# A hybrid attention layer on eight cores: masks, search rounds, memory products, head values and down products put at other places

## The chip, the cores and the metric

The kernel runs on 8 cores of one Trainium2 chip. All cores run the same program on different data and don't talk to each other: core n gets the window of 1024 tokens that ends with its own block of 128 tokens (zeros ahead of the sequence, masked by a key bias), and writes the output of its own block. The metric is the device time of the slowest core in microseconds. Each core has TensorE (PE), which multiplies matrices and transposes; VectorE (DVE) and ScalarE (ACT), which work on whole tiles; GpSimd (POOL); and SyncE (SP), whose queue issues the transfers between DRAM and the core's memory. Each engine runs its own instructions in order and waits on semaphores for the others.

## The reference, cut to what matters

One layer, with D_MODEL 1024, 1024 tokens, 256 memory tokens and D_FF 2816:

```python
h = RMSNorm(x); [A | B] = split(h @ W_in)
A: gated DeltaNet, 4 heads of 128, chunks of 64 tokens:
   q, k, v = l2norm/silu(causal conv of 4 taps)
   a_mat = strict(kb k^T * gamma);  t_mat = inverse(I + a_mat)
   u = t_mat vb;  w = t_mat (kb exp(decay))
   per chunk: v_new = u - w S;  o = q_dec S + qk v_new;  S = S*last + k_dec^T v_new
   out = rms_norm(o) * silu(z)
B: indexed sparse attention, 8 heads of 64:
   score = sum_h w relu(q_idx k_idx);  sel = top 256 of score
   out = softmax(q k^T - slope*dist over sel) v
x += concat(A, B) @ W_out
m = RMSNorm(mem);  k, v = split(m @ W_xkv)
x += softmax(qnorm(RMSNorm(x) @ W_xq) knorm(k)^T) v @ W_xo      (4 heads of 128)
x += (silu(h @ W_gate) * (h @ W_up)) @ W_down,  h = RMSNorm(x)
```

All is float32, so the kernel splits each operand of its large products in two halves that TensorE can multiply at full speed.

## The kernel before

**Units.** The weights come as a stream of units of 128 x 1024 words (512 KB), in the order of the list UNITS (lines 49 to 65): keys (dk) and indexer queries (iq), a small one, z, values (dv), the twelve convolved channel groups (g, of 128 channels each) with the sparse queries (dq), eight for the memory (mem), then output (wo), cross attention (xq, xo) and feed-forward: per block j of 256 hidden columns four units gu, and two units dn for the down product of the block before. SP loads a unit from DRAM into a raw slot WR (three slots up to the output weights, then sixteen more). ACT copies it rounded to fp32r (line 1382, tile WS half 0), DVE writes the remainder (line 1701, WS half 1): this is a *split*. TensorE multiplies fp32r operands in three passes (helper mm3, lines 826 to 828: low times high, high times low, high times high). The memory units are the exception: no split, plain fp32 matmuls (line 1240) from WR and the transposed memory MT.

**Order of the work.** `make_plan` writes one list of steps by hand, and each engine runs the steps that it has a function for, in that order. `use` adds a unit and then all splits that have a free slot; `splits` adds those alone; `some(n)` adds n rounds. So the place of a step in the plan sets what stands before it in the queue of every engine that takes part.

**The stages.** First come norms, keys and indexer, until the scores of the own 128 tokens against 1024 keys stand in `score`. The 256th largest is then searched bit by bit in 32 *rounds* (line 1490: ACT counts the scores above a candidate and sums them, DVE sets the next bit). Rounds lie between the value units, the unit z and the first convolved units. Then seven *masks* on DVE (lines 1804 to 1830) turn the result into an additive mask. Keys kD and values vD of the sparse attention are stored to DRAM and later loaded back (kD2, vD2). A convolved unit is a product, a copy to `raw` (conv), three taps on DVE and a silu on ACT.

The inverse t_mat of (I + a_mat) is made for the heads' chunks in four *pairs* b (0 to 3), each in parts GDN_PARTS: gate, g, y1, z1, ... z5, two products per doubling of the block size (line 1069), ACT copying Ym and DVE making Tm by predicated copies (lines 1916 and 1927) in between. A gate is a product of a mask matrix with gU (line 1135), whose exponent gives the decay; gU is one tile for each channel ch = b % 2, so POOL refills it for pairs 2 and 3 after pairs 0 and 1 are done (`gates_of`). Between the parts of pairs 0 and 1 stand the remaining g and dq units, taken from the list `between`; between those of pairs 2 and 3 the memory (norm, transposes, eight units) and the scan of the first chunks.

**The scan and the attention.** Chunk c has the steps ks (S times keys, line 1134), v (line 1148: the new values) and s (line 1155: the state's product, which DVE adds at line 1948). Chunks 8 to 15 each take one head h of the sparse attention between these steps: logits (line 1185, two halves), the mask, maximum and exponential (DVE line 1961, ACT line 1585, tile L), eight transposes (line 1199), copies of these into PT (one half by ACT, line 1382, one by DVE), and values (line 1207):

```python
for t in range(TT):
    mm = pe.matmul(ps[:, 5, h * SD:(h + 1) * SD], PT[:, t // 4, (t % 4) * P:(t % 4 + 1) * P],
                   vD2[:, t, h * SD:(h + 1) * SD], start=(t == 0), stop=(t == TT - 1), ...)
```

At the end the sums are inverted and multiplied in, and the result yB (tokens by channels) is transposed to YT for the output product.

**SP's queue.** Loads stand there in order and a load waits until its raw slot is free, so whatever SP waits for holds all that follows. Behind g3's unit SP loads the memory rows (M0, gM), then vD2 (after both stores), the gains, then kD2 (after the memory's transposes, m_tr 4), and then the memory weights from the fourth on.

**Feed-forward.** Per block j: four gu units, ff_act (silu and product), and, while block j+1's units run, the transposes of block j's result (ff_tr, line 1360) into AT, the stationary operand of the units dn, which come right behind block j+1's gu units.

## Time and profile before

| | |
|---|---|
| time, median of 3 runs | 633.94 us (630.52 to 636.08) |
| the profiled execution's own time | 634.26 us |
| its span (core 2, the slowest of 625.1 to 632.5) | 632.5 us |
| PE, busy | 590.8 us, 93% of the span |
| PE's weight loads, beside it | 476.8 us, 75% |
| DVE | 389.4 us, 62% |
| ACT | 344.7 us, 54% |
| POOL | 48.7 us, 8% |
| splits (119): ACT's copy, DVE's remainder | 123.4 us and 144.5 us |
| the chain that ended last | PE 66%, DVE 15%, ACT 13% |
| moved by DMA | 83.96 MB, mean 133 GB/s |

The span runs from the first to the last instruction of one core in one profiled execution; the time is measured by the device and has 1.8 us more around it. A row of an engine says how long it was busy; the waits of PE say what it stood for; a window's row gives the busy time of PE, PE's loads, DVE, ACT and POOL in a stretch, then the clock that TensorE was granted, as a share of full speed, the share of time in which DMA engines were busy, and GB/s.

### The profile page before, as it was taken

How to read it: one execution, taken by the hardware profiler on the slowest of the kernel's cores; microseconds unless marked ns; L12 is line 12 of the kernel's file. 1: busy time of each engine (PE TensorE's matmuls, PEld its weight loads, DVE VectorE, ACT ScalarE, POOL GpSimd, SP SyncE). 2: the span in 40 equal slices, each digit the busy share in tenths (PEclk: the TensorE clock that was granted, in tenths of full speed). 3: DMA queues.
4: the chain of work that ended last, by engine and by line, in shares of the span. 5: the costliest groups of instructions: out<-in, count | busy, mean ns of one | idle time of the engine just before them, and what ended most of it. 6: DMA issues, size and time to landing. Idle time of an engine off the chain costs nothing.

```text
span 632.5 us, 11266 instructions; the slowest of 8 cores (625.1 to 632.5 us)
## 1 busy us (share of the span) xinstructions
PE 590.8 (93%) x4674; PEld 476.8 (75%) x4674; DVE 389.4 (62%) x601; ACT 344.7 (54%) x535; POOL 48.7 (8%) x86
## 2 busy tenths in 40 slices
PE   8999999899979999799898999989999989899997
PEld 6997977699958877677786666567776778687875
DVE  4945537942324579955765523554654767799994
ACT  6834665669736864332645112233434868688882
POOL 8300000000010003000005100011110000000000
PEclk9999999899979999999797999999999999899999
DMA  8834110061072022112219422200080798999940
GB/s 243 292 124 134 59 42 0 35 226 42 1 232 68 33 68 68 34 35 67 68 44 291 167 73 90 75 1 1 7 272 23 235 342 298 310 344 338 312 182 33
DMA packets 21763, 83.96 MB, mean 133 GB/s; under 512 B 2716, under 2 KB 2767, under 8 KB 21200
## 3 DMA queue, kind: packets, MB, share of 16 engines
q1 hardware_dynamic: 21712, 83.24, 40.3%
q8 instruction: 37, 0.61, 0.4%
q14 instruction: 14, 0.11, 0.1%
HBM read 78.51 MB, written 4.72 MB: 132 GB/s over the span
## 4 chain that ended last, share of the span: by engine, by line
PE 66%; DVE 15%; ACT 13%; issue 5%; POOL 1%; POOLq 0%; ACTq 0%; DVEq 0%
PE ps L826 13%; PE ps L828 12%; PE ps L827 12%; PE ps L1069 6%; PE ps L1240 5%; DVE WS L1701 4%; ACT WS L1382 3%; ACT tally L1490 3%; PE ps L968 2%; PE ps L1207 2%; PE ps L1148 2%; PE ps L1199 1%; PE ps L1185 1%; PE ps L1134 1%; PE ps L1155 1%
## 5 line engine op out<-in xcount | busy, mean ns | idle before, releaser
L1701 DVE TENSOR_TENSOR WS<-WR,WS 128x1024 fp32r<-128x1024 f32 (+1 forms) x119 | 144.5, 1230 | 87.9 <-ACT WS L1382 82.7
L1382 ACT ACTIVATE WS<-WR 128x1024 fp32r<-128x1024 f32 (+1 forms) x119 | 123.4, 1053 | 46.2 <-PE ps L828 35.2
L826 PE MATMUL ps<-WS,HS 128*128 128x256 f32 (+1 forms) x288 | 87.3, 303 | 0.7 <-ACT relu L1481 0.7
L828 PE MATMUL ps<-WS,HS 128*128 128x256 f32 (+1 forms) x288 | 85.6, 297 | 0.0
L827 PE MATMUL ps<-WS,HS 128*128 128x256 f32 (+1 forms) x288 | 85.5, 297 | 0.0
L826 PE MATMUL ps<-HS,WS 128*128 128x512 f32 (+2 forms) x176 | 69.6, 395 | 4.6 <-DVE WS L1701 4.6
L828 PE MATMUL ps<-HS,WS 128*128 128x512 f32 (+2 forms) x176 | 66.6, 378 | 0.0
L827 PE MATMUL ps<-HS,WS 128*128 128x512 f32 (+2 forms) x176 | 66.5, 378 | 0.0
L826 PEld LDWEIGHTS ps<-WS,HS 128*128 128x128 f32 x288 | 55.7, 194 | 3.4 <-ACT relu L1481 1.1
L828 PEld LDWEIGHTS ps<-WS,HS 128*128 128x128 f32 x288 | 55.7, 193 | 1.4
L827 PEld LDWEIGHTS ps<-WS,HS 128*128 128x128 f32 x288 | 55.8, 194 | 1.2
L1490 ACT ACTIVATE tally<-score,cand 128x1024 f32<-128x1024 f32 x32 | 36.8, 1149 | 13.8 <-DVE cand L1800 13.3
L826 PEld LDWEIGHTS ps<-HS,WS 128*128 128x128 f32 (+1 forms) x176 | 33.6, 191 | 12.6 <-DVE WS L1701 5.0
L826 PE MATMUL ps<-WS,HO 128*128 128x512 f32 x96 | 38.9, 406 | 0.9 <-DVE HO L1705 0.5
L1382 ACT ACTIVATE Ym<-ps 128x512 f32<-128x512 f32 x20 | 11.9, 593 | 49.4 <-PE ps L1069 49.4
L827 PEld LDWEIGHTS ps<-HS,WS 128*128 128x128 f32 (+1 forms) x176 | 33.8, 192 | 6.5 <-issue 0.5
L828 PEld LDWEIGHTS ps<-HS,WS 128*128 128x128 f32 (+1 forms) x176 | 33.6, 191 | 6.5
L827 PE MATMUL ps<-WS,HO 128*128 128x512 f32 x96 | 37.6, 392 | 0.0
L828 PE MATMUL ps<-WS,HO 128*128 128x512 f32 x96 | 37.6, 391 | 0.0
L1240 PE MATMUL ps<-WR,MT 128*128 128x512 f32 x64 | 31.6, 616 | 0.0
L1069 PEld LDWEIGHTS ps<-Tm,Am 64*64 64x64 f32 x640 | 21.8, 143 | 11.7 <-issue 11.5
L1069 PE MATMUL ps<-Tm,Am 64*64 64x64 f32 x640 | 24.3, 230 | 5.7 <-DVE Tm L1916 3.3
(332 smaller groups left out, 1045.5 us busy)
## 6 DMA issues: line engine op xcount, KB each, us to landing
WR<-weights SPq DMA_DIRECT2D x126, 512.0 KB, 8.5
X<-xw SPq DMA_DIRECT2D x8, 512.0 KB, 10.6
kd_spill<-kD SPq DMA_DIRECT2D x1, 2048.0 KB, 11.9
vd_spill<-vD SPq DMA_DIRECT2D x1, 2048.0 KB, 9.2
vD<-vd_spill SPq DMA_DIRECT2D x1, 2048.0 KB, 13.8
kD<-kd_spill SPq DMA_DIRECT2D x1, 2048.0 KB, 9.5
M<-mem SPq DMA_DIRECT2D x2, 512.0 KB, 6.2
gB<-key_bias SPq DMA_DIRECT2D x1, 512.0 KB, 3.7
```

What stands on the lines that cost most here:

```text
L826: pe.matmul(acc, lhs[1], rhs[0], start=start, stop=False, skip_group_check=True)
L827: pe.matmul(acc, lhs[0], rhs[1], start=False, stop=False, skip_group_check=True)
L828: return pe.matmul(acc, lhs[0], rhs[0], start=False, stop=stop, skip_group_check=True)
L968: mm = pe.matmul(ps[:, 4 + e % 2, :], qI[:, h // 2, h % 2, :], kI[:, part, half * BANK:(half + 1) * BANK], start=(part == 0), stop=(part = ...
L1069: mm = pe.matmul(ps[r, bank, c], lhs[r, c], rhs[r, c], start=True, stop=True)
L1134: mm = pe.matmul(ps[r, 7, v0:v0 + P], both(kT, hl)[:, k0:k0 + CHUNK], S[:, c % 2, h * P:(h + 1) * P], start=(hl == 0), stop=(hl == 1), ski ...
L1148: mm = pe.matmul(ps[r, 6, (2 + hl) * P:(3 + hl) * P], TTm[b][r, ul * CHUNK:(ul + 1) * CHUNK], src, start=(hl == 0), stop=(hl == 1), skip_g ...
L1207: mm = pe.matmul(ps[:, 5, h * SD:(h + 1) * SD], PT[:, t // 4, (t % 4) * P:(t % 4 + 1) * P], vD2[:, t, h * SD:(h + 1) * SD], start=(t == 0) ...
L1240: mm = pe.matmul(ps[:, t, :], MT[:, kk, t * P:(t + 1) * P], WR[raw_slot(n)][:, k * BANK:(k + 1) * BANK], start=(kk == 0), stop=(kk == KT - ...
L1382: return act.activation(dst, src, ACT.Copy, **kw)
L1490: act.activation(tally[:, :], score[:, :], ACT.Sign, bias=cand[:, 0:1].bitcast(F32), scale=-1.0, accum_out=count[:, 0:1]).then_inc(rank_co ...
L1701: dve.tensor_tensor(s[:, 1, 0:cols], WR[raw_slot(n)][:, 0:cols], s[:, 0, 0:cols].bitcast(F32), ALU.subtract).then_inc(lo_made, 1)
```

## The change

What it does, part by part:

- Key transpositions 2 to 4 of the second key half stand inside the value unit dv 0 0, as three steps at tiles 2, 3 and 5 (before: two steps at tiles 2 and 4, and one ahead of the unit).
- The rounds: 2 + 1 between the value copies of dv 1 1 (before 2 + 2 + 1), five behind the splits that follow z3, and eight in the four g units that follow (before twelve).
- The masks leave their place ahead of the key gram and the four that followed it in the pieces between, and stand between the parts of the inverse of pairs 0 and 1, behind z1, y2, z2, z2, y3, z3, z3.
- The first gates of all four pairs stand together at the start of pairs 0 and 1. POOL makes the gates of pairs 2 and 3 early, into the unused half of gam; the multiplications that it did in one step (dM) are two for pairs 2 and 3.
- The memory's rows are loaded behind g4's unit, normed behind gate_sums, stored to DRAM (mem_spill) and loaded back behind g2 into a part of HS that is then free; they are transposed behind the last part of pair 1 (k) and at the start of pairs 2 and 3, evacuated as two halves (ACT and DVE), and the memory units get splits and three fp32r passes, spread over the 28 places between the parts of pairs 2 and 3.
- kD2 is loaded back before the output weights' first units as before, but vD2 only after the last memory unit.
- Logits are issued in two halves at different places; the row maximum (DVE) stands behind the state's addition; the probabilities' transposes stand at the end of a chunk; values are computed for two heads at once in every second chunk, in two halves, with vD2 as the stationary operand and the transposed probabilities as the moving one, so the result comes as channels by tokens. The sums' reciprocals are brought into that form by eight products with the identity (dsa_sum).
- The down products of block j come behind the gu units of block j+2, the transposes of block 0 behind i = 1 like the others; there are 15 raw slots instead of 16 at the end.

The core of the diff:

```diff
-for _j in range(FFB + 1):
+for _j in range(FFB + 2):
     if _j < FFB:
         UNITS += [("gu", _j, i) for i in range(4)]
-    if _j:
-        UNITS += [("dn", 2 * _j - 2), ("dn", 2 * _j - 1)]
+    if _j > 1:
+        UNITS += [("dn", 2 * _j - 4), ("dn", 2 * _j - 3)]
...
     for i in range(4):
-        some((2, 2, 1, 0)[i])
+        some((2, 1, 0, 0)[i])
         add("v_out", 1, i)
     splits()
     add("gate_sums")
+    add("mem_norm")
     use("z", 2, hold=True)
     use("z", 3, hold=True)
     splits()
+    some(5)
...
         for k in range(1, 4):
-            some(i < 3)
+            some(i < 2)
             add("tap", 4 + i, k)
         some(i < 3)
...
     add("silu", 3)
-    for i in range(3):
-        add("mask", i)
...
-    between[-1] += [("tap", 11, k) for k in range(1, 4)]
     for u in range(4):
-        between += [[("quarter", AT["g", u], 0)],
-                    [("use", "g", u), ("conv", u), ("silu", 7 + u), ("splits",)] + [("tap", u, k) for k in range(1, 4)]]
+        late = [[("tap", 11, 1)], [("tap", 11, 3)] + [("tap", 0, k) for k in range(1, 4)], [], []][u]
+        silus = [[], [("silu", 7), ("silu", 8)], [("silu", 9)], [("silu", 10)]][u]
+        between += [[("quarter", AT["g", u], 0)] + late,
+                    [("use", "g", u), ("conv", u)] + silus + [("splits",)]
+                    + ([("tap", u, k) for k in range(1, 4)] if u else [("tap", 11, 2)])]
...
-    for i in range(4):
-        between[i].append(("mask", 3 + i))
+    masks = [("z1", 1), ("y2", 1), ("z2", 0), ("z2", 1), ("y3", 1), ("z3", 0), ("z3", 1)]
     for part in GDN_PARTS:
         for b in range(2):
             add("prep", b, part)
+            if (part, b) in masks:
+                add("mask", masks.index((part, b)))
             next_of(between)
+        if part == "gate":
+            add("prep", 2, part)
+            add("prep", 3, part)
+        elif part == "k":
+            add("mem_tr", 0)
...
-        return [[("mem_half", AT["mem", i])], [("use", "mem", i)]]
+        return [[("mem_half", AT["mem", i])], [("use", "mem", i), ("splits",)]]
...
     for h, c in enumerate(range(8, NCHUNK)):
+        last = c == NCHUNK - 1
         add("ks", c)
         if c >= 14:
             add("qs", c)
-        add("probs", h)
+        if last:
+            add("probs", h)
+        elif h % 2:
+            add("logits_0", h + 1)
+        elif h:
+            add("values", h // 2 - 1, 0)
+            add("values", h // 2 - 1, 1)
         add("v", c)
-        if h in (2, 3, 4):
-            splits(1)
-        if h + 1 < SH:
+        if not last:
+            if h % 2 == 0:
+                add("logits_0", h + 1)
             add("logits", h + 1)
-        if c < NCHUNK - 1:
             add("s", c)
+            add("lmax", h + 1)
         if c >= 14:
             add("out", c)
-        add("values", h)
+        if not last:
+            add("probs", h)
     add("dsa_sum")
+    add("values", SH // 2 - 1, 0)
+    add("values", SH // 2 - 1, 1)
+    add("dsa_out")
     add("gdn_norm")
-    add("dsa_out")
...
-    for j in range(FFB + 1):
+    for j in range(FFB + 2):
         if j < FFB:
             for i in range(4):
                 use("gu", j, i)
-                if j and i == (2 if j == 1 else 1):
+                if j and i == 1:
                     add("ff_tr", j - 1)
             add("ff_act", j)
-        else:
+        elif j == FFB:
             add("ff_tr", j - 1)
-        if j:
-            use("dn", 2 * j - 2)
-            use("dn", 2 * j - 1)
+        if j > 1:
+            use("dn", 2 * j - 4)
+            use("dn", 2 * j - 3)
...
+                elif n == AT["g", 4]:
+                    sp.wait_ge(d_out, 16)
+                    for t in range(2):
+                        sp.dma_start(M_in[:, t, :], mem[t * P:(t + 1) * P, :]).then_inc(m_in, 16)
+                    sp.dma_start(gM[:, :], g_mem[0:1, :].to_broadcast([P, D])).then_inc(m_in, 16)
+                elif n == AT["g", 7]:
+                    sp.wait_ge(m_xn, 2)
+                    sp.dma_start(m_dram[:, :], M_in[:, :, :].rearrange("p t c -> p (t c)")).then_inc(m_rows, 16)
+                elif n == AT["g", 2]:
+                    sp.wait_ge(unit_done, AT["g", 11] + 1)
+                    sp.wait_ge(m_rows, 16)
...
+            sp.wait_ge(m_tr, 4)
             sp.wait_ge(d_out, 32)
...
             sp.dma_start(kD2[:, :, :].rearrange("p a t -> p (a t)"), kd_dram[:, :]).then_inc(d_in, 16)
             for n in range(N_MEMORY + RING, N_WO + RING):
                 load(n)
+            sp.wait_ge(unit_done, AT["mem", 7] + 1)
+            sp.wait_ge(d_in, 16)
+            sp.dma_start(vD2[:, :, :].rearrange("p t c -> p (t c)"), vd_dram[:, :]).then_inc(d_in, 16)
...
+            def values(a, part):
+                pe.wait_ge(pte[part], 2 * a + 2)
...
+                for t in range(TT // 2 * part, TT // 2 * (part + 1)):
+                    for hh in range(2):
+                        h = 2 * a + hh
+                        mm = pe.matmul(ps[SD * hh:SD * (hh + 1), 5, a * P:(a + 1) * P], vD2[:, t, h * SD:(h + 1) * SD],
+                                       PT[hh][:, part, (t % 4) * P:(t % 4 + 1) * P], start=(t == 0), stop=(t == TT - 1),
+                                       skip_group_check=True)
...
+            def dsa_sum():
+                for half in range(2):
+                    pe.wait_ge(pte[half], SH)
                 busy(4)
                 pe.wait_ge(yb, 1)
...
+                for h in range(SH):
+                    mm = pe.matmul(ps[SD * (h % 2):SD * (h % 2 + 1), 2, h // 2 * P:(h // 2 + 1) * P],
+                                   bc(lrec[:, h:h + 1], [P, SD]), ident[:, :], start=True, stop=True)
...
                 for k in range(2):
                     kk = 2 * (i % 4) + k
-                    mm = pe.matmul(ps[:, t, :], MT[:, kk, t * P:(t + 1) * P], WR[raw_slot(n)][:, k * BANK:(k + 1) * BANK],
-                                   start=(kk == 0), stop=(kk == KT - 1), skip_group_check=True)
+                    mm = mm3(ps[:, t, :], [MT[s][:, kk, t * P:(t + 1) * P] for s in range(2)], ws(n, k * BANK, (k + 1) * BANK),
+                             kk == 0, kk == KT - 1)
...
             def probs(h):
                 act.wait_ge(ptr, 2 * h + 1)
-                if h:
-                    act.wait_ge(pv, h)
-                copy(PT[:, 0, :], ps[:, 2, :]).then_inc(pte, 1)
+                if h >= 2:
+                    act.wait_ge(pv, h // 2)
+                copy(PT[h % 2][:, 0, :], ps[:, 2, :]).then_inc(pte[0], 1)
```

## Rows read from the trace of the kernel before

**Rows 1.** Waits of PE: releaser, then us in all, count, longest.

```profile
PE ps L826 <- DVE WS L1701: 5.0, 2, 4.6
...
PE ps L1069 <- DVE Tm L1916: 3.3, 2, 1.9
...
PE ps L826 <- DVE AT__216 L1705: 3.1, 2, 2.2
...
PE ps L1069 <- DVE Tm L1927: 2.5, 1, 2.5
...
PE ps L957 <- DVE kn L1738: 1.9, 1, 1.9
...
PE ps L1010 <- DVE ek L1863: 1.5, 2, 1.4
```

**Rows 2.** Windows: length; busy PE, PEld, DVE, ACT, POOL; clock, DMA share, GB/s.

```profile
121.60:125.00 3.40, 3.40 (x19) 3.40 (x18) 3.23 (x8) 3.13 (x5) 0.00 (x0) 0.50 0.27 110
...
544.80:548.20 3.40, 3.40 (x10) 2.62 (x9) 1.31 (x2) 1.42 (x2) 0.00 (x0) 0.50 0.93 313
...
560.00:600.00 40.00, 40.00 (x179) 32.00 (x178) 37.45 (x39) 32.86 (x39) 0.00 (x0) 1.00 1.00 329
...
269.30:343.30 74.00, 67.73 (x823) 57.33 (x820) 45.32 (x61) 33.30 (x56) 5.17 (x4) 0.93 0.30 96
...
343.30:425.40 82.10, 78.42 (x1031) 52.24 (x1030) 37.26 (x62) 18.69 (x32) 10.60 (x10) 0.98 0.27 89
```

**Rows 3.** Groups by line: count; busy us, mean ns; idle before, releaser.

```profile
L1701 DVE TENSOR_TENSOR WS<-WR,WS 128x1024 fp32r<-128x1024 f32 (+1 forms) x119 | 144.5, 1230 | 87.9 <-ACT WS L1382 82.7
...
L1240 PE MATMUL ps<-WR,MT 128*128 128x512 f32 x64 | 31.6, 616 | 0.0
...
L1207 PE MATMUL ps<-vD,PT 128*128 128x64 f32 x128 | 16.0, 278 | 0.0
...
L1490 ACT ACTIVATE tally<-score,cand 128x1024 f32<-128x1024 f32 x32 | 36.8, 1149 | 13.8 <-DVE cand L1800 13.3
...
L1134 PE MATMUL ps<-S,kT 128*64 128x128 f32 x120 | 10.3, 295 | 1.2 <-DVE S L1948 0.8
...
L1961 DVE CUSTOM_DVE_ANT_0 L<-score,ps 128x1024 f32<-128x1024 f32 x8 | 9.8, 1219 | 7.2 <-PE ps L1185 7.2
...
L1948 DVE TENSOR_TENSOR S<-Sl,ps 128x512 f32<-128x512 f32 x14 | 9.6, 684 | 6.4 <-PE ps L1155 6.4
...
L1585 ACT ACTIVATE L<-L,lmax 128x1024 f32<-128x1024 f32 x8 | 9.2, 1148 | 20.5 <-DVE lmax L1961 20.5
...
L1382 ACT ACTIVATE PT<-ps 128x512 f32<-128x512 f32 x8 | 4.8, 597 | 8.1 <-PE ps L1199 8.1
```

**Rows 4.** ACT's timeline at g6's split: start, duration, wait in brackets.

```profile
186.32 1.06 ACT L1382 ACTIVATE WS<-WR 128x1024 fp32r<-128x1024 f32 x1 [7.72 <-DMA WR<-weights]
```

**Rows 5.** DVE's timeline: first of mask 0, mask 2, mask 3.

```profile
235.25 0.15 DVE L1810 SCALAR_TENSOR_TENSOR kup<-thr 128x1 f32<-128x1 f32 x1
...
239.25 0.75 DVE L1822 TENSOR_SCALAR tally<-score,kth 128x1024 f32<-128x1024 f32 x1
...
254.91 2.29 DVE L1824 TENSOR_TENSOR_SCAN order<-ones,tally 128x1024 f32<-128x1024 f32 x1
```

**Rows 6.** PE's timeline in the scan, chunks 9 to 15, and its end.

```profile
433.39 0.66 PE L1134 MATMUL ps<-S,kT 128*64 128x128 f32 x8
...
433.98 1.09 PE L1199 MATMUL ps<-ident,L 128*128 128x128 f32 x8
...
474.17 0.66 PE L1134 MATMUL ps<-S,kT 128*64 128x128 f32 x8
...
483.45 0.49 PE L826 MATMUL ps<-WS,YT 128*128 128x512 f32 x1 [0.19 <-DVE YT L1705]
```

**Rows 7.** DMA issues: count, KB each, median us from issue to landing.

```profile
kD<-kd_spill SPq DMA_DIRECT2D x1, 2048.0 KB, 9.5
```

**Rows 8.** PE's timeline at the first feed-forward transposes.

```profile
539.41 0.44 PE L1360 MATMUL ps<-ident,prod 128*128 128x128 f32 x2 [0.83 <-DVE prod L2077]
```

## What the change does to the time

> **What bounds the kernel now.** I read the page's table of engines first: TensorE (PE) is busy 93% of the span, so what counts is PE's own work and the 42 us in which it stands. Second the waits of PE: only a few are long, and they are late rounds and splits, late inverse steps and the gated feed-forward [rows 1]. Third, windows: after such waits the granted clock is 0.50, the lower of its two levels (1.2 GHz), in seven stretches of together 27.3 us (the first and the last of them: [rows 2]); matmuls run at half rate there, so up to 13.6 us are lost. In the steady feed-forward the clock is 1.00 (2.4 GHz) and a record of PE starts every 40.0 / 179 = 0.22 us; nearly all of them are fp32r matmuls of 512 columns, and I take 0.23 for one [rows 2]. Last, groups by line for the price of each operation [rows 3], and timelines at the places that the diff moves.
>
> The profiled execution took 634.26 us, its span 632.5 plus 1.8 around it; the median of the runs is 633.94, so a difference worked out from the trace can be taken from either. I go through the program in six stretches, in microseconds of that span.
>
> **1. Key and value units, rounds, up to the first gram (119 to 236).** The third key transposition moves two tiles into the value unit; the wait of 1.9 for kn goes, or shrinks to the 0.4 that DVE's split needs, and with it the half-clock stretch behind it [rows 1, 2]: PE is about 3 ahead. At 174 PE stands 4.6 for the split of g4 [rows 1], because ACT has two search rounds and three copies of values before it. Two rounds fewer there, 2 x 1.85 (1.15 on ACT [rows 3], the reading of its sum, and DVE's answer), and a round chain that starts some 2 earlier let the convolution unit start near 173.6 instead of 178.7. But the rounds are not gone: five stand behind the splits of g5 and g6, and g6's weights land late, since SP issues them behind the store of vD and ACT already waits 7.7 for them [rows 4]. With the landing near 181 the five rounds end near 191.6, just where ACT took the first convolution before (191.9). Nine rounds are left instead of twelve, minus 3 x 1.9 of ACT; the memory norm (two squares of 1.05, a table load of 1.28, two roots: 4.4) lies in ACT's idle time before g6 lands. What follows on ACT and DVE (taps, silu, splits) then ends near 233.7 instead of 236.4, while PE has finished g8 near 228.5: the wait moves to the first gram and is worth about 5 there. Gain 2.5; the ends are 0 (rounds only moved) and 7 (the wait doesn't come back).
>
> **2. From the gram to the first two inverse steps (236 to 269).** Masks 0 to 2 hold DVE from 235.25 to 240.0 and masks 3 to 6, of which the scan of 2.3 is shown, 2.3 + 1.3 + 1.3 + 1.2 [rows 5]: 10.8 together. They leave this stretch, so the wait for the key sums (1.4) and the two for Tm (1.8 and 1.2) go [rows 1]: minus 4.4. The gates of pairs 2 and 3 come in, two fp32 products of 1.0 each: plus 2.0. The 5 us of standing before the gram draw a half-clock stretch: plus 2.5, between 1.7 and 3.4 by the stretches seen. Sum +0.1. POOL's four multiplications of 1.3 stand beside it and are wanted only at the next pairs.
>
> **3. Inverse steps of pairs 0 and 1 (269.3 to 343.3, the first new value).** Before: 74.0, of which PE stands 6.3 (2.5 of it for Tm), and the clock's 0.93 costs 5.1 [rows 1, 2]. Without these and without the gates (2.1, four records) it is 60.5; sixteen transposes of memory at 0.14 (eight in 1.1, [rows 6]) come in: 62.9. DVE had 45.3 in it [rows 2]; masks add 9.8 net, three memory splits 3.7, two remainders 1.4, and the scaling of memory (3.6) has left: 56.6 of 63, in one queue. Following that queue: mask 5, the first tap of channel 11 and the key-query norm come between the two predicated copies of step 3, so the fourth product of pair 1 waits 1.9; silu 7 goes behind that tap, which holds ACT, the query transposes' evacuation and with it the z transposes by 2.3; the split of unit 37 then stands before the copies of step 4 and holds the value transposes and step 5 by 3 to 4. I take 8 of waits: 70.9, a gain of 3. Bounds: no waits, minus 11; all 11.3 of added DVE work on the path and half clock again, plus 3. SP's waits here (for g11, for the memory rows) have only loads of g3 and mem 0 behind them, wanted 15 us later.
>
> **4. Pairs 2 and 3 with the memory units (343.3 to 425.4).** The 32 plain fp32 products take 31.6 us of PE, 0.99 each (a plain fp32 product leaves two records) [rows 3]; as three fp32r passes they take 32 x 3 x 0.23 = 22.1: minus 9.5. PE is the bound here (busy 78.4 of 82.1, [rows 2]), so this is real. Transposes of memory have moved ahead: minus 2.4; the half-clock stretch at 343.4 follows the gate's wait and goes: minus 1.7. Eight splits and the first three of the output weights come in, 11 x 1.23 on DVE [rows 3]; DVE stands for more than half of this stretch [rows 2], so they hide. The copy of memory values now queues behind a split: plus 1.0. The norm of memory keys and the bare chain of chunks 7 and 8 cost 3.2 of waits before; now they are filled with logits, but a split and the norm stand before chunk 6's copy: 3.2 again. One wait is new and long: the split of mem 3 sits at the head of ACT and DVE until its weights land, and SP issues these behind kD's way back (9.5 us, [rows 7]), which starts only after the last memory transpose. Behind it are Ym copies and u. I count ACT held from 338 to 351, with PE's queue (gram, three memory halves, two inverse products, state) long enough by 1 or 2 us: 0. If that cover is short it costs up to 8. Sum minus 12.6.
>
> **5. The second half of the scan with attention (425.4 to 483.4, the first output product).** Values: a head now takes 8 products of 250 ns (L1207: 16.0 / 64); in the new form a stationary of 64 columns and 128 moving ones alternate over two column halves, as from_keys does: L1134, 10.3 / 60 = 0.17 [rows 3]. So 64 x 0.08 = 5 us of PE go. The Trainium skill, "TensorEngine Tiling (Array Packing)", section Theoretical Speedup, says that a stationary of at most 64 columns can give up to 2x; by that rule 64 products at 0.125 would save 8, and the row's 0.17 shows less than that. But the order of ACT changes as well. The row maximum comes after the state's addition on DVE, and ACT's exponential for the next head stands before the copy of this head's transposed probabilities. From the end of a chunk's state product: addition 0.69, maximum 1.3, exponential 1.3, copy 0.6 [rows 3] make 3.95 with the hops. The head-pair product needs that copy and PE is there after transposes (1.1) and from_keys (0.66), at 1.8: it stands 2.2 in every second chunk. So a pair of chunks takes 9.5 + 5.6 = 15.1. Before, three pairs took 474.2 - 433.4 = 40.8 [rows 6], 13.3 each without the queries' 0.7 in the last: plus 1.8 three times, 5.4. Chunk 8 had a half-clock stretch: minus 1.8. At the end (9.3 from the last from_keys to 483.45, [rows 6]) the order is held likewise: probabilities, copy, four dummy products, eight reciprocal products and a value product of 2.6, then 2.2 of multiply, copy and remainder: 12.3, plus 3.0. One of the three waits of 2.2 draws a half-clock stretch (of the waits in [rows 1] the 2.5 for Tm was followed by one, the 1.8 was not): plus 1.7. Sum +8.3. Bounds: minus 7 if the waits overlap with something (5 of PE work and 1.8 of clock), plus 15 if each draws half clock for 6.8.
>
> **6. Output, cross attention, feed-forward (483 to 632).** Fifteen raw slots instead of sixteen are no loss: at the end loads are issued 14 us before use. Down products two blocks behind remove the waits for AT (2.2 and 0.9) [rows 1]. But the transposes of block 0 now stand one unit earlier: they wait for prod at 539.36 with PE there at 537.2, 2.2 instead of the 0.8 shown [rows 8]; a half-clock stretch then remains. 542.6 against 543.4 at the same work, and 0.9 at the end: minus 1.7.
>
> **Sum.** -2.5 + 0.1 - 3.0 - 12.6 + 8.3 - 1.7 = -11.4: 634.3 - 11.4 = 622.9.
>
> **Rivals.** *All hides (606.6).* Stretch 3 has few waits (minus 8 instead of 3) and stretch 5 gets its 3 us (minus 3 instead of plus 8.3). For it: PE's own work falls in both. Against: one in-order queue on each engine, walked above. 25%. *The weights of mem 3 come too late (632).* ACT and DVE stand for kD's 9.5 us and PE reaches the first z product with nothing left: 8 more and 1.7 of clock. For it: the cover is 1 to 2 us. Against: PE's queue of 13 us of work. 17%. This also stands for the change not doing what it says, waits only changing place. *Slower: the scan runs at the low clock (646).* Each pair's wait of 2.2 lowers the clock, and at half rate a pair's 12 us of PE work become 24. If it holds through the three pairs but one half, plus 23: 646. It is slower than before from 12 us on, that is when the low level covers over half of PE's scan. For it: stretches of 6.8 followed waits of 4.6 and 2.4. Against: the 2.0 us of chain waits at 422 to 425 drew 3.4 us once, then none. 8%.
>
> **How the numbers follow.** Forecast 622.9 with 50%; its own range by half the open ends is 615 to 630. The four cases and their spread: range 607 to 633, which leaves the slower rival and the edges out. A measurement of this kernel tells about 1% (6.3 us) from no change. Faster by over 1% is below 627.6: most of the forecast (0.42) and all of the first rival (0.25), 0.67; within 1%: 0.08 + 0.15, 0.23; slower: 0.08 and a little of the others, 0.10.
>
> **What would show it.** Right: L1240's products at 0.23 and some 22 us; a PE wait for silu before the first gram; no wait for Tm at 261 and 267; PE waiting for PT (ACT) in every second chunk with the exponential ended just before; the first feed-forward transposes waiting for prod; fewer half-clock stretches before 343. Wrong: scan pairs at 12 us (stretch 5), DVE idle for a third of stretch 3, ACT held at mem 3 with PE idle, or more than 27 us of half clock.

## The result and the profile after

The changed kernel takes 626.6 us (median of 4 runs, 625.85 to 627.23). Against the kernel before the ratio is 0.9887, with a 95% interval of 0.9841 to 0.9934: 1.1% faster, some 7 us where 11.4 were forecast. In the profiled execution the span of the slowest core (core 1) is 625.5 us. In some executions of the kernel before and of most experiments a few cores are granted less of the clock for long (0.81 from the feed-forward on in the traces of e2, e8 and e9), which takes 10 us and more, so the ratios and times below go by executions without it where there were any, and experiments are compared by their stretches as well.

The windows of the changed kernel follow, with the same columns as [rows 2]; they begin at the same instructions as the forecast's stretches (first gram, end of the second inverse product, first new value, keys of chunk 8, first output product).

```profile
236.00:267.60 31.60, 30.84 (x336) 23.97 (x334) 25.03 (x34) 14.50 (x18) 11.88 (x8) 0.94 0.18 51
267.60:338.00 70.40, 65.33 (x835) 55.79 (x832) 54.81 (x77) 32.40 (x54) 0.00 (x0) 0.98 0.23 76
338.00:416.30 78.30, 72.63 (x1045) 57.72 (x1045) 45.49 (x71) 22.48 (x33) 8.12 (x8) 0.94 0.33 109
416.30:480.90 64.60, 55.36 (x465) 39.24 (x464) 25.48 (x53) 19.93 (x40) 6.49 (x7) 0.89 0.19 66
480.90:622.30 141.40, 134.14 (x640) 108.28 (x640) 116.83 (x132) 106.11 (x135) 0.00 (x0) 1.00 0.80 268
```

| stretch | before, us | after, us | change | change, median of 8 cores | forecast |
|---|---|---|---|---|---|
| up to the first gram | 236.5 | 235.8 | -0.7 | -2.9 | -2.5 |
| to the end of the second inverse product | 32.8 | 31.8 | -1.0 | -1.0 | +0.1 |
| inverse steps of pairs 0 and 1 | 74.0 | 70.4 | -3.6 | -0.8 | -3.0 |
| pairs 2 and 3, memory units | 82.1 | 78.3 | -3.8 | -7.5 | -12.6 |
| second half of the scan | 58.1 | 64.7 | +6.6 | +6.1 | +8.3 |
| output to the end | 149.1 | 144.5 | -4.5 | -3.0 | -1.7 |
| span | 632.5 | 625.5 | -7.0 | -9.7 | -11.4 |

The first columns are of the slowest core of each profile (core 2 before, core 1 after). Each stretch of the median column is the median of the eight cores by itself: the slowest core gained less than the others, and at other places.

The waits of TensorE on that core, of which [rows 1] had other ones:

```profile
PE ps L1262 <- ACT PT L1449: 5.8, 3, 2.1
PE ps L1054 <- ACT kT L1579: 5.2, 1, 5.2
PE ps L870 <- DVE WS L1774: 3.2, 3, 2.4
PE ps L1114 <- DVE Tm L2000: 2.9, 1, 2.9
PE ps L1202 <- ACT vn L1449: 2.7, 1, 2.7
PE ps L1193 <- DVE u L2010: 2.3, 2, 1.4
PE ps L1427 <- DVE prod L2156: 2.2, 1, 2.2
...
PE ps L870 <- ACT vX L1449: 1.1, 1, 1.1
```

Four of these waits were named in the forecast: PT in the scan, kT at the first gram (5 forecast, 5.2 here), Tm between the two copies of the third step (1.9 and 2.9), and the product in the feed-forward (2.2 and 2.2). The waits of [rows 1] for a split (4.6), the key (1.9), the key sums and AT are gone or shorter. So the change takes out one set of waits and puts in another (TensorE stands for 41.7 us of the span before and 46.8 after), and what stays as gain is TensorE's own work: 590.8 us busy before, 578.7 after.

What the forecast did not have is a long low clock in chunks 6 to 8. The granted clock of the changed kernel is 0.50 for 37.5 us in five stretches on this core (the seven stretches of the kernel before make 30.7, not the 27.3 that the forecast counted), and 20.5 of them are one stretch, from 406.7 to 427.2. Two cores of the same execution differ most in that place. First the long stretch and a window of core 1, then the same window of core 7:

```profile
406.74:427.22 20.48, 19.16 (x95) 12.86 (x90) 7.39 (x15) 5.82 (x10) 3.12 (x3) 0.50 0.07 29
402.00:427.00 25.00, 21.00 (x143) 14.44 (x139) 11.21 (x19) 8.63 (x14) 3.12 (x3) 0.59 0.22 85
```

```profile
402.00:427.00 25.00, 18.40 (x184) 12.98 (x186) 13.56 (x26) 9.89 (x17) 4.17 (x4) 0.99 0.21 83
```

Core 7 issues 184 records of TensorE in these 25 us, core 1 only 143, with a wait for vn of 2.7 on both. From the first new value to the first output product core 7 takes 74.0 + 61.0 us, core 1 78.3 + 64.7; core 7 ends at 618.3, core 1 at 625.5. Cores 0, 3 and 5 have 20.5 us of low clock there too, in two pieces, but reach the first gram 2.2 to 4.1 earlier than core 1 and end at 619.2 to 621.5. Core 1 is late at both places and sets the time.

### The profile page after: what moved, and what is told of

Same layout as the page of the kernel before. It is cut to its first block, busy times and chain, and to the rows that moved or that the text cites. A ratio compares the mean times of both kernels' runs of the same rounds, so it can differ in the third digit from the quotient of the medians.

```text
span 625.5 us, 11399 instructions; the slowest of 8 cores (616.9 to 625.5 us)
## 1 busy us (share of the span) xinstructions
PE 578.7 (93%) x4718; PEld 475.9 (76%) x4718; DVE 399.9 (64%) x613; ACT 350.0 (56%) x543; POOL 48.7 (8%) x86
## 3 DMA queue, kind: packets, MB, share of 16 engines
q1 hardware_dynamic: 22912, 85.34, 41.7%
## 4 chain that ended last, share of the span: by engine, by line
PE 54%; DVE 19%; ACT 14%; issue 7%; DMA 5%; SPq 0%; ACTq 0%; DVEq 0%
PE ps L870 11%; PE ps L872 11%; PE ps L871 11%; DVE WS L1774 6%; DMA WR<-weights 5%; ACT tally L1557 4%; PE ps L1114 4%; ACT WS L1449 4%; PE ps L1237 3%; PE ps L1012 2%; PE ps L1202 2%; PE ps L1262 1%; PE ps L1193 1%; DVE kT L1925 1%; DVE xn L1797 1%
## 5 line engine op out<-in xcount | busy, mean ns | idle before, releaser
L1774 DVE TENSOR_TENSOR WS<-WR,WS 128x1024 fp32r<-128x1024 f32 (+1 forms) x127 | 153.7, 1226 | 82.3 <-ACT WS L1449 77.8
L1449 ACT ACTIVATE WS<-WR 128x1024 fp32r<-128x1024 f32 (+1 forms) x127 | 131.9, 1053 | 74.3 <-PE ps L872 54.7
L870 PE MATMUL ps<-HS,WS 128*128 128x512 f32 (+2 forms) x176 | 68.5, 389 | 2.6 <-DVE WS L1774 2.4
L872 PE MATMUL ps<-HS,WS 128*128 128x512 f32 (+2 forms) x176 | 65.5, 372 | 0.0
L871 PE MATMUL ps<-HS,WS 128*128 128x512 f32 (+2 forms) x176 | 65.5, 372 | 0.0
L870 PEld LDWEIGHTS ps<-HS,WS 128*128 128x128 f32 (+1 forms) x176 | 32.9, 187 | 10.8 <-DVE WS L1774 2.9
L872 PEld LDWEIGHTS ps<-HS,WS 128*128 128x128 f32 (+1 forms) x176 | 32.9, 187 | 6.4
L871 PEld LDWEIGHTS ps<-HS,WS 128*128 128x128 f32 (+1 forms) x176 | 32.9, 187 | 6.3 <-issue 0.5
L872 PE MATMUL ps<-WS,HO 128*128 128x512 f32 x96 | 37.5, 391 | 0.0
L871 PE MATMUL ps<-WS,HO 128*128 128x512 f32 x96 | 37.5, 390 | 0.0
L2021 DVE TENSOR_TENSOR S<-Sl,ps 128x512 f32<-128x512 f32 x14 | 9.5, 679 | 37.0 <-PE ps L1202 37.0
L860 POOL TENSOR_TENSOR Sl<-S,lastb 128x512 f32<-128x512 f32 x14 | 14.6, 1043 | 186.4 <-DVE S L2021 103.5
```

Of the source, the lines that this page charges most:

```text
L860: pool.tensor_tensor(Sl[:, :].rearrange("p (a l c) -> p a l c", a=2, l=2), S[:, (c + 1) % 2, :].rearrange("p (a l c) -> p a l c", a=2, l=2 ...
L870: pe.matmul(acc, lhs[1], rhs[0], start=start, stop=False, skip_group_check=True)
L871: pe.matmul(acc, lhs[0], rhs[1], start=False, stop=False, skip_group_check=True)
L872: return pe.matmul(acc, lhs[0], rhs[0], start=False, stop=stop, skip_group_check=True)
L1449: return act.activation(dst, src, ACT.Copy, **kw)
L1774: dve.tensor_tensor(s[:, 1, 0:cols], WR[raw_slot(n)][:, 0:cols], s[:, 0, 0:cols].bitcast(F32), ALU.subtract).then_inc(lo_made, 1)
```

## The experiments

All start from the changed kernel. Ratios are to the kernel before, so 0.9887 is the changed kernel's.

**e1, ACT's order in the scan.**

```diff
         if not last:
             add("probs", h)
+            add("exp", h + 1)
```

(with ACT's exponential taken out of the step "logits" and put into "exp").

> One edit to the changed kernel: on ACT the exponential of the next head stands behind the copy of this head's transposed probabilities, not ahead of it; nothing else moves. Theory (ACT's queue sets the wait): TensorE's three waits of the value products for PT (5.8 us together, longest 2.1) and the 0.9 of the transposes fall to under 0.6 together, no wait for the exponential or the maximum of over 0.5 takes their place, so the scan is 5 to 6.5 us shorter, and 1.7 more where the half-clock stretch behind the first of them goes: about 620 (618.5 to 621.5). Rival (the chain of maximum, exponential and copy is as long in either order): TensorE then waits for the exponential ahead of the next transposes instead, and the time is within 2 us of the changed kernel's 626.6.

Measured: ratio 0.9777 (0.9739 to 0.9816), 620.2 us. ACT's timeline at the head of the first wait, of the changed kernel and then of e1 (start, duration, operation, wait in brackets):

```profile
432.14 1.15 ACT L1652 ACTIVATE L<-L,lmax 128x1024 f32<-128x1024 f32 x1 [2.98 <-DVE lmax L2034]
433.20 0.18 ACT L1652 ACTIVATION_READ_ACCUMULATOR L<-L,lmax 128x1 f32 x1
433.29 0.57 ACT L1449 ACTIVATE PT<-ps 128x512 f32<-128x512 f32 x1
```

```profile
430.38 0.60 ACT L1451 ACTIVATE PT<-ps 128x512 f32<-128x512 f32 x1 [1.69 <-PE ps L1252]
431.67 1.15 ACT L1654 ACTIVATE L<-L,lmax 128x1024 f32<-128x1024 f32 x1 [0.69 <-DVE lmax L2036]
```

In the changed kernel ACT stands 2.98 at the exponential while the transposes, whose copy is next in its queue, are done at 431.25. In e1 the copy runs in that idle time, and the exponential still finds the maximum only just made: it loses nothing. The three waits for PT are gone, and from the keys of chunk 8 to the first output product it is 56.6 instead of 64.7 us. The theory holds; its rival falls. The low clock of chunks 6 to 8 stays, 17 to 20.5 us on all eight cores, so the waits for PT don't draw it.

**e2, the norm of the memory keys later.**

```diff
-    halves[15] += [("mem_k",)]
+    between[27] = [("mem_k",)]
...
     add("ks", 7)
-    add("mem_k_tr")
     add("v", 7)
-    add("logits_0", 0)
     add("s", 7)
+    add("mem_k_tr")
+    add("logits_0", 0)
     add("logits", 0)
```

> One edit to the changed kernel: the norm of the memory keys (ACT's square, table load and root, DVE's sums and products) stands behind chunk 6's copy and state instead of ahead of them, and the transposes of the memory keys and both halves of the first logits behind chunk 7's state. Theory (the waits of TensorE between 402 and 418 draw the low clock that holds from 406.7 to 427.2): the wait of 2.7 for the copy of chunk 6 goes, chunk 7's chain waits 1.5 to 2.5 in small pieces instead, and half-clock time in the stretch 395 to 440 falls from 23.9 us to under 12: 618 to 624. Rival (the bare chain of chunks 7 and 8 with its small waits draws it as well): half clock there stays at 15 or more, and the time is 626 to 629.

Measured: 0.9940 (0.9906 to 0.9973), 630.6 us, slower than the changed kernel. The wait for vn is gone, but the norm now holds DVE ahead of u. A wait of core 1 and its window from 395 to 440:

```profile
PE ps L1193 <- DVE u L2010: 4.4, 2, 3.5
```

```profile
395.00:440.00 45.00, 37.93 (x270) 25.77 (x269) 17.47 (x32) 12.52 (x20) 4.17 (x4) 0.70 0.13 47
```

A granted clock of 0.70 over 45 us means 27 us at half; three cores have 10.2 there, the others 23.9 to 27.3. My theory that moving the norm would take the low clock away fell here. It doesn't tell which of waiting and work draws it, since a wait of 3.5 took the place of the 2.7; e10 does.

**e3, the first feed-forward transposes one unit later.**

```diff
-                if j and i == 1:
+                if j and i == (2 if j == 1 else 1):
```

> One edit to the changed kernel: the first feed-forward transposes stand behind the third unit of block 1 instead of the second, as the kernel before had them; the down products stay two blocks behind. Theory (the product of gate and up, made by DVE, is what is late there): TensorE's wait of 2.2 for it falls to under 0.9 and nothing is late behind it, since the down products of block 0 come six units later: minus 1.4 to minus 2.4, 624.2 to 625.2. Rival (the time lies in the stream of weights or in DVE's splits behind that place): the wait comes back at a split or at AT, and the time stays within 0.7 of 626.6.

Measured: 0.9873 (0.9828 to 0.9918), 626.2 us: inside the noise of the changed kernel. The wait:

```profile
PE ps L1427 <- DVE prod L2156: 1.8, 2, 1.0
```

It falls from 2.2 to 0.85, and 1.0 comes back at the next block, because DVE is still behind with its splits. The gain in waits is 0.4, and for the time the rival holds. But on no core of that profile a half-clock stretch follows, where five of the eight cores of the changed kernel had one of 3.4 at that place: from the first output product to the end all cores take 144.0 or 144.1, those five had taken 146.0 to 146.3, the other three, core 1 among them, 144.5 to 144.7.

**e4, the values stored one load later.**

```diff
-                elif n == AT["g", 5]:
+                elif n == AT["g", 6]:
                     sp.wait_ge(v_ev, 8)
```

> One edit to the changed kernel: SP stores the values (vD) behind the load of g6's weights, one load later, so that g6's weights no longer wait for the last value copy. Theory (the lateness of g6's weights holds the five rounds and with them all that ACT and DVE do up to the first gram): ACT's idle 5.6 us ahead of g6's split goes, TensorE's wait of 5.2 for kT at the first gram falls to under 1.5, and the half-clock stretch of 6.8 behind it goes or halves: minus 4 to minus 7.5, 619 to 622.5. Rival (DVE's taps and rounds set the end of kT whatever the weights do): the wait for kT stays at 3.5 or more, and the time is within 2 us of 626.6.

Measured: 0.9780 (0.9731 to 0.9829); the three lowest of its six times are 619.1 to 620.3. ACT at g6's split, in the changed kernel and in e4 (where the splits of g5 and g6 are one row):

```profile
185.01 1.06 ACT L1449 ACTIVATE WS<-WR 128x1024 fp32r<-128x1024 f32 x1 [5.60 <-DMA WR<-weights]
```

```profile
178.79 2.00 ACT L1449 ACTIVATE WS<-WR 128x1024 fp32r<-128x1024 f32 x2
180.69 1.13 ACT L1557 ACTIVATE tally<-score,cand 128x1024 f32<-128x1024 f32 x1
```

ACT's idle 5.6 is gone and no wait for kT at the first gram is left among TensorE's, nor a half-clock stretch about it on any core. SP's queue at that place, the store and g6's load in the changed kernel and then that load in e4:

```profile
173.24 0.33 SPq L746 DMA_DIRECT2D vd_spill<-vD  x1
173.61 0.43 SPq L701 DMA_DIRECT2D WR<-weights  x1
```

```profile
168.64 0.33 SPq L701 DMA_DIRECT2D WR<-weights  x1
```

So one store in SP's queue was worth 5.2 us of TensorE's time 60 us later. The edit takes two things away: the load is issued 5.0 earlier, as it no longer stands behind the store's wait for the last value copy, and it lands 3.3 after its issue instead of 11.4, as the 2 MB of the store no longer move beside it. No run parts the two. The theory holds.

**e5, the masks where they were.**

```diff
     add("silu", 3)
+    for i in range(3):
+        add("mask", i)
...
-    masks = [("z1", 1), ("y2", 1), ("z2", 0), ("z2", 1), ("y3", 1), ("z3", 0), ("z3", 1)]
+    for i in range(4):
+        between[i].append(("mask", 3 + i))
+    masks = []
```

> One edit to the changed kernel: the seven masks stand where the kernel before had them (three behind the last silu ahead of the gram, four in the first pieces behind it); all else stays. Theory (the masks' new place removes waits around the gram and costs little between the inverse steps): the waits for the key sums (1.4) and for Tm at the first two inverse products (1.8 and 1.2; now 0.7) come back, while the wait for Tm at 308 (2.8) shrinks to 1 to 2.5: the stretch from the gram to the second inverse product gets 2.5 to 4 longer, and the time is 628 to 630.5. Rival (DVE is late either way, the waits only change place): within 1 us of 626.6.

Measured: 627.2 us, against 626.6: no difference (the ratio, 0.9827 with 0.9763 to 0.9891, is from a comparison in which the kernel before took 634 to 642). The waits for kT and Tm:

```profile
PE ps L1058 <- ACT kT L1583: 3.4, 1, 3.4
...
PE ps L1118 <- DVE Tm L1993: 2.8, 1, 2.8
...
PE ps L1118 <- DVE Tm L2004: 0.5, 1, 0.5
```

Tm at the second inverse product is back (0.8 in the changed kernel) and Tm between the copies of the third step is down from 2.9 to 0.5; kT's 3.4 instead of 5.2 lies within what the cores of the changed kernel have (2.2 to 5.2). The stretch from the gram to the first product of Ym gets 3.8 longer, the next, to the first new value, 3.5 shorter. The rival holds: the masks' new place only moves DVE's lateness.

**e6, the down products one block behind.** The order of the units and the plan's last loop as in the kernel before, the transposes of block 0 as in the changed one.

> One edit to the changed kernel: the down products come one block behind the gated units again, as in the kernel before; the first transposes stay behind the second unit of block 1, and there are 15 raw slots. Theory (two blocks of distance remove the waits for AT): a wait for AT of 1 to 2.2 at the first down products and one of 0.9 at the end come back beside the 2.2 for the product, so the part from the first output product to the end, 141.3 in the changed kernel on its slowest core, gets 1.5 to 3.5 longer: 628 to 630. Rival (the transposes one unit earlier already cover AT, the distance gives nothing): within 1 us of 626.6.

Measured: 0.9890 (0.9851 to 0.9929); the eight lowest of its thirteen times have a median of 627.3, within the noise of 626.6. The part from the first output product to the last product takes 144.6 on its slowest core, core 5, against 141.3, and this is among its waits again:

```profile
PE ps L870 <- DVE AT__218 L1778: 0.9, 1, 0.9
```

The wait of 2.2 for AT at the first down products doesn't come back, as the earlier transposes cover it. Of the 3.3 a half-clock stretch that core 1 of the changed kernel didn't have makes some 1.6. Like cores show the rest: up to the end of the span the cores with that stretch take 147.8 to 147.9 here and 146.0 to 146.3 in the changed kernel, those without it 146.2 or 146.3 and 144.5 to 144.7. So two blocks of distance are worth some 1.7 in this part, 0.9 of it AT at the end; where the other 0.8 lies isn't settled. The theory's gain is there, without the wait that it named first; the time by itself doesn't tell theory from rival.

**e7, one plain product instead of three passes.** The lower halves are left out of the memory's keys and values.

```diff
-                    mm = mm3(ps[:, t, :], [MT[s][:, kk, t * P:(t + 1) * P] for s in range(2)], ws(n, k * BANK, (k + 1) * BANK),
-                             kk == 0, kk == KT - 1)
+                    mm = pe.matmul(ps[:, t, :], MT[0][:, kk, t * P:(t + 1) * P].bitcast(F32),
+                                   ws(n, k * BANK, (k + 1) * BANK)[0].bitcast(F32),
+                                   start=(kk == 0), stop=(kk == KT - 1), skip_group_check=True)
```

> One edit to the changed kernel: the memory units take one plain fp32 product of the two upper halves instead of the three fp32r passes; splits, transposes, waits and places stay, and the lower halves are left out of the memory's keys and values. It measures what the passes are worth by themselves. Theory (a group of six passes between small products takes 1.59 us from its start to the next start, in the profile of the changed kernel, and a group of two plain products took 1.91 before): 16 groups x 0.32 = 5 more on TensorE, the stretch of pairs 2 and 3 some 4 to 6 longer, and 630 to 633. Rival (the predicted price, 0.23 a pass and 0.99 a product): 9.5 more, 635 to 637. A second rival (the products lie beside the waits of that stretch): under 2 more.

Measured: the four lowest of its six times have a median of 629.4 us, 2.8 more than 626.6 (ratio 0.9866, 0.9790 to 0.9941, in the same comparison as e5's). The products of the memory alone, in a window of the changed kernel and then of e7:

```profile
338.00:402.00 64.00, 26.12 (x96) 16.86 (x96) 0.83 (x2) 0.00 (x0) 1.00 0.32 100
```

```profile
336.00:408.00 72.00, 31.24 (x64) 10.93 (x64) 2.57 (x4) 1.08 (x2) 1.00 0.27 93
```

5.1 us of TensorE, not 9.5. The stretch of pairs 2 and 3 takes 78.3 on the three cores of e7 that have no low clock in it, 74.0 on core 7 of the changed kernel: 4.3 more, as the theory said, though the time stays just under its range. One group of the changed kernel shows why:

```profile
339.69 0.50 PE L870 MATMUL ps<-WS,MT 128*128 128x512 f32 x1
340.03 0.39 PE L871 MATMUL ps<-WS,MT 128*128 128x512 f32 x1
340.26 0.40 PE L872 MATMUL ps<-WS,MT 128*128 128x512 f32 x1
...
340.95 0.40 PE L872 MATMUL ps<-WS,MT 128*128 128x512 f32 x1
341.28 0.71 PE L1202 MATMUL ps<-vn,kdec 64*128 64x128 f32 x8
```

Inside the group a pass starts every 0.23, as forecast; the first takes 0.34 to the second and the last 0.33 to the next operation. So six cost 1.59, or 0.265 each, and 16 groups cost up to 3.4 more than 0.23 a pass (less where two groups stand together).

**e8, e1 and e4 together.**

> Two edits to the changed kernel together: the copy of the transposed probabilities ahead of the next exponential on ACT, and the store of the values behind g6's load on SP. Theory (two separate places, so the gains add): the scan is 6 shorter and the stretch up to the gram 5 to 6, so 612.5 to 616.5. Rival (what one gives the other takes back, for example a low clock that falls elsewhere): 618 or more.

Measured: 0.9605 (0.9517 to 0.9692); the three lowest of its six times are 612.9 to 613.0. The gains add. The low clock in chunks 6 to 8 stays, 17 to 20.5 us on five of its eight cores.

**e9, the memory units earlier.** e8, and: kD is loaded back behind the first three memory weights, the copy of the memory values stands ahead of the split, and `between[4 + i * 23 // 13]` becomes `20 // 13`.

> The two edits on ACT's copy and SP's store, and three more in the stretch of pairs 2 and 3: kD is loaded back behind the first three memory weights instead of ahead of them, the copy of the memory values stands ahead of the split instead of behind it, and the memory units are spread over 23 places instead of 26, so that the norm of the memory keys comes while inverse products are left to fill TensorE. Theory (these waits are separate, 1.3 for u, 1.0 for the values, 2.7 for the copy of chunk 6, and the last one draws the low clock at 402 to 427): the first two go, the third falls under 1, half-clock time in that stretch falls from 17 to 20 us to under 10: 5 to 9 under the kernel with the two edits alone, 605 to 610. Rival (the low clock comes from the bare chain of chunks 7 and 8, whatever the norm does): two or three of these waits go, the low clock stays, and the time is 1 to 4 under the kernel with two edits.

Measured: 0.9789 (0.9695 to 0.9884), 622.7 us at the lowest. The time doesn't tell theory from rival here; the waits do:

```profile
PE ps L1182 <- DVE S L2024: 3.3, 1, 3.3
```

u's wait at 352 and the one for the memory values are gone. vn's 2.7 became 3.3 for the state, since the norm now holds DVE in chunk 5 to 6; 17 to 20.5 us of low clock stay on every core. For the third edit the rival holds.

**e10, TensorE kept at work.** e8 with dummy products ahead of three waits.

```diff
+            def fill(count):
+                p0_free(14, "qs")
+                for _ in range(count):
+                    pe.matmul(ps[:, 4, 0:P], ident[:, :], ident[:, :], start=True, stop=True)
```

(16 at the head of chunk 6's state, 2 of chunk 7's keys, 7 of chunk 8's values).

> The kernel with the two edits on ACT's copy and SP's store, and 25 dummy products of 128 columns put on TensorE in front of three waits: 16 ahead of chunk 6's state (the wait of 2.7), 2 ahead of chunk 7's keys, 7 ahead of chunk 8's values; they are written to a bank that nothing reads then. Nothing else is added or left out. Theory (TensorE's standing between 392 and 406 draws the low clock of 17 to 20 us): with these waits filled half-clock time between 390 and 425 falls under 8 us on most cores and the time falls by 4 to 7 against the kernel with the two edits alone, 612.9. Rival (the low clock comes from what TensorE does there, small products and transposes one after another, not from its standing): half clock stays at 14 or more and the time is 612 to 616.

Measured: 0.9603 (0.9548 to 0.9657); the four lowest of its six times are 608.3 to 610.5, 4 less than e8's. From the keys of chunk 8 to the first output product it takes 53.3 on its slowest core, e8 60.1. The windows from 390 to 425, of e8 (core 1, then core 6) and of e10 (core 6):

```profile
390.00:425.00 35.00, 30.90 (x229) 21.72 (x229) 16.09 (x28) 11.13 (x17) 3.64 (x4) 0.71 0.16 61
390.00:425.00 35.00, 29.34 (x295) 20.22 (x293) 18.51 (x35) 15.10 (x25) 5.31 (x6) 1.00 0.17 61
```

```profile
390.00:425.00 35.00, 34.40 (x336) 26.27 (x336) 17.89 (x33) 13.02 (x21) 4.82 (x5) 1.00 0.16 61
```

The clock is 1.00 and no core of e10 has a half-clock stretch between 390 and 510. The same chain of real work, at the same places, runs at the high level once TensorE has something to do in its waits: its standing drew the low clock, not the kind of work. It doesn't draw it each time: cores 6 and 7 of e8 met the same waits and had no low clock there. They also give the price of the dummies. Core 6 of e8 takes 73.0 us from the first new value to the keys of chunk 8, and 52.9 from there to the first output product; the best cores of e10 take 74.0 and 53.3, since the first sixteen take longer than the wait that they fill:

```profile
393.13 3.84 PE L1179 MATMUL ps<-ident 128*128 128x128 f32 x32
```

(core 0 of e10, two records for each product). So the dummies cost 1.4 against the chain at the high level, and e10's gain of 4 is what is left after that. The Trainium skill, page "TensorE: Matmul & The Clock Gate", section "A second HAM failure mode: psum-queue depth-cycling", describes another kernel in which frequent short idles between groups of matmuls make the clock go back and forth between its two levels, which lowers the throughput. The traces here agree: 0.71 with the waits on core 1 of e8, 1.00 without them on every core of e10.

**e11, the sixth and seventh mask later.**

```diff
-    masks = [("z1", 1), ("y2", 1), ("z2", 0), ("z2", 1), ("y3", 1), ("z3", 0), ("z3", 1)]
+    masks = [("z1", 1), ("y2", 1), ("z2", 0), ("z2", 1), ("y3", 1), ("z3", 1), ("y4", 1)]
```

> One edit to the changed kernel: the sixth mask stands behind z3 of pair 1 instead of z3 of pair 0, and the seventh behind y4 of pair 1. Theory (DVE's queue between the two predicated copies of the third step, with a mask of 1.2, a tap of 1.3 and the norm of the queries, holds the fourth product): TensorE's wait for Tm at 308 falls from 2.8 to 1.4 to 1.8 and no other grows by more than 0.5, so the stretch from the second inverse product to the first new value, 67.5, falls to 66 to 66.5 and the time to 625 to 626.5. Rival (ACT's root in the norm of the queries ends last there, not DVE's queue): the wait stays at 2.5 or more.

Measured: 0.9851 (0.9784 to 0.9919); the four lowest of its seven times are 623.4 to 626.0. Both waits at hand:

```profile
PE ps L1096 <- ACT qD L1622: 2.4, 1, 2.4
...
PE ps L1114 <- DVE Tm L2000: 1.6, 1, 1.6
```

Tm falls from 2.9 to 1.6, as the theory said, and the wait for qD grows from 0.7 to 2.4, which it had excluded; the stretch takes 66.9 on that core instead of 67.5, not the 66 to 66.5 of the theory, and 66.9 to 69.0 on the others. The rival (the wait for Tm stays, held by ACT's root) falls too. As with e5, a queue that is full only moves its wait.

**e12, all that helped.** e10, with e3's edit and two of e9's (kD behind the memory weights, the values' copy ahead of the split).

> The kernel with the two edits on ACT's copy and SP's store and the 25 dummy products, and three more edits: kD is loaded back behind the first three memory weights, the copy of the memory values stands ahead of the split that follows the fourth memory unit, and the first feed-forward transposes stand behind the third unit of block 1. Theory (the waits that are left in pairs 2 and 3 and at the first transposes are separate): the wait of 1.4 for u and of 1.0 for the memory values go, the 2.2 for the product becomes 1.8 in two pieces without a half-clock stretch behind it: 3 to 5 less than with the fills alone, 604 to 606.5. Rival (ACT and DVE are late there anyway, a wait that goes comes back two steps on): 607.5 to 610.

Measured: 604.0 us (602.8 to 604.9), 0.9519 (0.9494 to 0.9543): 4.8% faster than the kernel before, 3.6% than the changed one. The theory holds, at the lower end of its range: the waits for u and for the memory values are gone, and pairs 2 and 3 take 73.0 on every core, 74.0 to 75.6 in e10. TensorE's share of the span rises to 95%, and on its slowest core one half-clock stretch of 3.4 is left besides the last microseconds:

```profile
span 602.4 us, 11499 instructions; the slowest of 8 cores (598.8 to 602.4 us)
...
PE 571.2 (95%) x4768; PEld 472.1 (78%) x4768; DVE 399.7 (66%) x613; ACT 350.6 (58%) x543; POOL 49.4 (8%) x86
```

## Why the prediction came out as it did

The direction and the range held, and most of the mechanisms were there at the named place. The sum of the spans was off by 4.4, and that is what is left of errors of both signs. One of the forecast's own signs of being wrong came true: more than 27 us of half clock, 37.5 here.

1. *Up to the first gram* (-2.5 forecast, -0.7). The wait of 5 for kT came, by the chain that the forecast followed (e4 shows it: the store, g6's weights, the rounds). The weights were split at 185.0 where it had them landing near 181, so less was left. The cores bear this out: on core 3 they are split at 180.8 and the gram starts at 231.7, on core 6 at 181.3 and 231.7, on core 1 at 185.0 and 235.8. The half-clock stretch of 6.8 at the split went on this core, and one of 6.8 came about the gram, from 232.7. (Nine rounds are left for the g units, as the forecast has it; the eight in the section on the change are wrong.)
2. *Gram to inverse, and pairs 0 and 1* (-2.9, -4.6). The removed waits were as told, but for 0.8 at the second inverse product, and the new one for Tm came. The others that the forecast told for pairs 0 and 1 (2.3 for the query and z transposes, 3 to 4 for the values and step 5) measured 0.7 and 1.3, so the waits there are 4.9 and not 8; against that TensorE is busy for 65.3 and not for 62.9, 1.7 of it a half-clock stretch of 3.4 that the forecast had taken out. That its -3.0 came near -3.6 is luck of two errors. What it took as a gain of the masks' place is none by itself (e5). On this core the gain comes from the clock, 0.98 instead of 0.93, with 3.4 us at half instead of 10.2: the waits for the squares of the queries and for the gate are gone. Five cores of the kernel before had taken 70.2 to 71.2 there; every core of the changed one takes 70.4.
3. *Memory units* (-12.6, -3.8). This is the step that failed, by 8.8. The products were worth 5.1 to 5.5 instead of 9.5: the price of a pass was taken from the steady feed-forward, and here six passes stand alone between small products (e7). The cover for the weights of mem 3 was short by 1.4 (the wait for u; gone in e9 and e12, where kD stands behind these weights), told as 0 with up to 8 open. And chunks 6 to 8 fell to the low clock, where the forecast had none: 9.6 us of the long stretch lie in this part, so up to 4.8 are lost, and core 7, without it, takes 4.3 less. The three make some 10; what gave back 1 to 2 of it is not assigned. Without the clock (core 7, 74.0) the term of the products is the largest miss.
4. *Scan* (+8.3, +6.6). The wait for PT by ACT's order was told at 2.2 in every second chunk and measured 2.1, 2.1 and 1.6 (e1: gone by one swap). Three pairs of chunks took 43.9 where the forecast had 46.0 and the kernel before 40.8. The value products cost less than forecast. In e10, at full clock, their group by line (records, busy us, mean ns) is

```profile
L1275 PE MATMUL ps<-PT,vD 128*64 128x128 f32 x128 | 8.1, 274 | 0.1
```

or 0.127 for each of the 64. I had 0.17 from a row of short groups and gave the rule of the Trainium skill, page "TensorEngine Tiling (Array Packing)", section "Theoretical Speedup", as the other price, an estimate: half of the 0.25, 0.125. Here the price by that rule came out and the one of the row that I chose did not: from_keys stands in groups of four products, the values in groups of sixteen, which I take for the reason; no run varies the length of a group alone. The saving went into the waits for PT and into the clock: 14.3 us of the scan at half, so up to 7.1 lost, against 1.7 before; core 7, with 3.4 at half, takes 61.0, or 3.7 less than core 1.
5. *Output to the end* (-1.7, -4.5). The wait for the product is there with its 2.2; the half-clock stretch that was to remain is missing on core 1 (1.7; five other cores have it), and 1.1 is not assigned.

Of the rivals, the slower one had the right kind of mechanism at another place: TensorE's waits hold the clock down, and not those for PT that it named (e1), behind which core 1 has one stretch of 3.4. The low clock began earlier, in chunk 6 instead of chunk 9, and lasted 20.5 us instead of three pairs, so it cost some 8 by the difference to core 7, and not 23. Core 7, at 0.99 there, ended at 618.3: with the 1.7 around the span that is 620, below the forecast.

## What to carry to other kernels

Take the price of a matmul from a group as long as the one that you plan: six passes of 512 columns alone cost 0.265 each and in a steady stream 0.23; sixteen products of 64-column stationaries 0.127 and four 0.17. Before moving work off a wait, follow the queue that takes it: the masks and the norm here moved their waits and gained nothing, while swaps that cost an engine nothing (a copy into ACT's idle time, a load ahead of a large store that waits) gave some 7 us each. Where a dependent chain makes TensorE stand for 2 to 3 us between small products, look at the granted clock behind it: dummy products in three such waits cost 1.4, as some ran longer than the wait, and still gave back 4.

## What was not expected of the hardware

The price of a wait is not fixed. The same program with the same waits had no half-clock time from 402 to 425 on core 7 and 20.5 us from 406.7 on core 1, in one execution; begun between 399 and 425, it was none (core 7), 6.8 to 10.2 (cores 2, 4, 6) or 20.5 (cores 0, 1, 3, 5). Four of eight cores had the longest, and the slowest core sets the time, so this chain of waits cost nearly its worst case.
